# Tile 0 and tile 1 of a fused GLA and sliding-window layer: order of weight halves, attention pairs and gate work

### What does this kernel compute?

```python
shift, scale, gate = jnp.split(jax.nn.silu(c) @ w_ada + b_ada, 3, axis=-1)
h = rmsnorm(x, g_pre) * (1.0 + scale[:, None, :]) + shift[:, None, :]
proj = h @ w_in                      # gq, gk, gv, gg, ga, sq, sk, sv, sg
...
log_a = jax.nn.log_sigmoid((ga @ w_alpha + b_alpha)) / GLA_TAU
o_gla, S_new = gla_recurrence(q, k, v, log_a, S0)
o_gla = rmsnorm(o_gla, gla_norm_g).reshape(B, T, GLA_WIDTH) * jax.nn.silu(gg)
...
o_swa = sink_attention(qb, band(k), band(v), mask, swa_sinks)   # window of 2 chunks of 64
o_swa = o_swa.reshape(B, T, SWA_WIDTH) * jax.nn.silu(sg)
o = jnp.concatenate([o_gla, o_swa], axis=-1) @ w_out
y = x + gate[:, None, :] * rmsnorm(o, g_post)
```

### What was edited?

In tile 0 every product first takes all products that need the upper weight half, then those with the lower. In tiles 0 and 1 the splitting of the GLA pairs stands in front of the softmax. In tile 0 the gate work stands behind the GLA pairs and the lower half of the probabilities, the next tile's input stands behind the last weight splits, the ScalarE splits input unit 10 earlier, and the last unit of the gate weights passes through slot 1 instead of slot 3.

```diff
--- before.py
+++ after.py
@@ -51,7 +51,7 @@
 GATE_UNIT = 2 * D // UNIT
 UNITS = [("ada", i, slot) for i, slot in enumerate((7, 8, 9, 10, 12, 13, 14, 15))]
 UNITS += [("in", i, slot) for i, slot in enumerate((3, 4, 5, 6, 2, 1, 3, 4, 5, 6, 1, 3))]
-UNITS += [("ada", GATE_UNIT + i, slot) for i, slot in enumerate((4, 5, 6, 3))]
+UNITS += [("ada", GATE_UNIT + i, slot) for i, slot in enumerate((4, 5, 6, 1))]
 
 WO_LO = [2 * i + 2 for i in range(OUT_UNITS - 1)] + [2 * OUT_UNITS - 1]
 WO_HI = [0, 1] + [2 * i - 1 for i in range(2, OUT_UNITS)]
@@ -487,6 +487,17 @@
                                          stop=(c == KC - 1 and n == 2))
                 return last
 
+            def upper_first(out, operands, units):
+
+                pe.wait_ge(w_half, units)
+                for c in range(KC):
+                    for i in range(2):
+                        pe.matmul(out, *operands(c, i, 0), start=(c == 0 and i == 0), stop=False)
+                pe.wait_ge(w_split, units)
+                for c in range(KC):
+                    last = pe.matmul(out, *operands(c, 0, 1), start=False, stop=(c == KC - 1))
+                return last
+
             def modulation(wave):
 
                 for together in ((0, 1), (2, 3)) if wave == 1 else ((0, 1, 2, 3),):
@@ -592,7 +603,9 @@
                 def project(bank, width, col, done):
 
                     if c.first:
-                        pe.wait_ge(w_split, in_units_before[col])
+                        upper_first(bank[:, 0:width], lambda cc, i, j: (h(cc, i), (w_hi, w_lo)[j][:, cc, col:col + width]),
+                                    in_units_before[col]).then_inc(done, 1)
+                        return
                     split_product(bank[:, 0:width], h,
                                   lambda cc, i: (w_hi, w_lo)[i][:, cc, col:col + width]).then_inc(done, 1)
 
@@ -605,10 +618,12 @@
                 else:
                     pe.wait_ge(sem["at_d"], t)
                 for b in range(4):
-                    if c.first and b % 2 == 0:
-                        pe.wait_ge(w_split, b // 2 + 1)
-                    last = split_product(qk_ch[:, b, :],
-                                         lambda cc, i: (w_hi, w_lo)[i][:, cc, W_QK + b * P:W_QK + (b + 1) * P], h)
+                    cols = slice(W_QK + b * P, W_QK + (b + 1) * P)
+                    if c.first:
+                        last = upper_first(qk_ch[:, b, :], lambda cc, i, j: ((w_hi, w_lo)[j][:, cc, cols], h(cc, i)),
+                                           b // 2 + 1)
+                    else:
+                        last = split_product(qk_ch[:, b, :], lambda cc, i: (w_hi, w_lo)[i][:, cc, cols], h)
                 last.then_inc(sem["qk_mm"], 1)
                 if c.prev:
 
@@ -975,6 +990,17 @@
                 rsqrt_of(y_r[:, :], y_ln[:, :], y_ss[:, :], D * WSCALE * WSCALE, sem["y_lnd"], sem["y_rs"], n,
                          ln_scale[:, :])
 
+            def sg_exp(t):
+                act.wait_ge(sem["sg_mm"], t + 1)
+                act.wait_ge(sem["gg_x"], t + 1)
+                act.activation(etmp[:, :], bank7[:, :], ACT.Exp, scale=-DESCALE).then_inc(sem["sg_e"], 1)
+
+            def at_hi(t):
+                act.wait_ge(sem["a_masked"], t + 1)
+                act.activation(aT[0:64, 0, :, :, :], qk_d[0:64, :, :, :], ACT.Copy)
+                act.activation(aT[64:128, 0, :, :, 64:128], qk_d[64:128, :, :, 64:128], ACT.Copy)
+                act.activation(k_tok[:, 0, :, :], kt_ps, ACT.Copy).then_inc(sem["at_hi"], 1)
+
             def program(c):
                 t, par = c.t, c.par
                 if c.prev:
@@ -1015,7 +1041,7 @@
                 act.wait_ge(sem["gat_mm"], t + 1)
                 act.activation(gaT[0:2 * LOWRANK, :], gaT_ps, ACT.Copy).then_inc(sem["gat_ev"], 1)
                 if c.first:
-                    split_hi([("in", 8), ("in", 9)])
+                    split_hi([("in", 8), ("in", 9), ("in", 10)])
                 if c.prev:
                     act.wait_ge(sem["mix_swa"], t)
                     if not c.last:
@@ -1045,7 +1071,7 @@
                 if c.second:
                     split_hi([("out", 4), ("out", 5)])
                 if c.first:
-                    split_hi([("in", 10), ("in", 11)])
+                    split_hi([("in", 11)])
                 act.wait_ge(sem["bc_d"], t + 1)
                 if c.prev:
                     act.wait_ge(sem["a_mm"], t)
@@ -1062,9 +1088,10 @@
                 act.wait_ge(sem["gg_mm"], t + 1)
                 act.wait_ge(sem["pair_dma"], 48 * (t + 1))
                 act.activation(etmp[:, :], bank6[:, :], ACT.Exp, scale=-DESCALE).then_inc(sem["gg_e"], 1)
-                act.wait_ge(sem["sg_mm"], t + 1)
-                act.wait_ge(sem["gg_x"], t + 1)
-                act.activation(etmp[:, :], bank7[:, :], ACT.Exp, scale=-DESCALE).then_inc(sem["sg_e"], 1)
+                if not c.first:
+                    sg_exp(t)
+                if c.first or c.second:
+                    at_hi(t)
                 act.wait_ge(sem["m_neg"], t + 1)
                 if c.last:
                     act.wait_ge(sem["xt_mm"], 2)
@@ -1084,10 +1111,10 @@
                 else:
                     act.wait_ge(sem["h_dma"], 32)
                 act.activation(pair_tok[:, 0, :], late[:, 0:D], ACT.Copy).then_inc(sem["p_hi"], 1)
-                act.wait_ge(sem["a_masked"], t + 1)
-                act.activation(aT[0:64, 0, :, :, :], qk_d[0:64, :, :, :], ACT.Copy)
-                act.activation(aT[64:128, 0, :, :, 64:128], qk_d[64:128, :, :, 64:128], ACT.Copy)
-                act.activation(k_tok[:, 0, :, :], kt_ps, ACT.Copy).then_inc(sem["at_hi"], 1)
+                if c.first:
+                    sg_exp(t)
+                if not (c.first or c.second):
+                    at_hi(t)
 
             def sample():
 
@@ -1343,6 +1370,27 @@
                 dve.scalar_tensor_tensor(y_buf[buf], pairP[:, :], y_r[:, :], gate_row, ALU.mult, ALU.mult)\
                    .then_inc(sem["y_mul"], 1)
 
+            def p_lo(t):
+                dve.wait_ge(sem["p_hi"], t + 1)
+                dve.tensor_tensor(pair_tok[:, 1, :], late[:, 0:D], pair_tok[:, 0, :], ALU.subtract)\
+                   .then_inc(sem["p_lo"], 1)
+
+            def gg_gate(t):
+                dve.wait_ge(sem["gg_e"], t + 1)
+                dve.tensor_scalar(etmp[:, :], etmp[:, :], 1.0, None, ALU.add).then_inc(sem["gg_1"], 1)
+                dve.wait_ge(sem["gg_1"], t + 1)
+                dve.reciprocal(etmp[:, :], etmp[:, :]).then_inc(sem["gg_r"], 1)
+                dve.wait_ge(sem["gg_r"], t + 1)
+                dve.scalar_tensor_tensor(gates[:, 0:512], bank6[:, :], DESCALE, etmp[:, :], ALU.mult, ALU.mult)\
+                   .then_inc(sem["gg_x"], 1)
+
+            def at_lo(t):
+                dve.wait_ge(sem["at_hi"], t + 1)
+                dve.tensor_tensor(aT[0:64, 1, :, :, :], qk_d[0:64, :, :, :], aT[0:64, 0, :, :, :], ALU.subtract)
+                dve.tensor_tensor(aT[64:128, 1, :, :, 64:128], qk_d[64:128, :, :, 64:128],
+                                  aT[64:128, 0, :, :, 64:128], ALU.subtract)
+                dve.tensor_tensor(k_tok[:, 1, :, :], kt_ps, k_tok[:, 0, :, :], ALU.subtract).then_inc(sem["at_d"], 1)
+
             def program(c):
                 t, par = c.t, c.par
                 if c.prev and not c.last:
@@ -1401,8 +1449,6 @@
                 dve.tensor_tensor(q_pair[:, :, 1, :], heads_tok[:, 0:8, :], q_pair[:, :, 0, :], ALU.subtract)
                 dve.tensor_tensor(k_pair[:, :, 1, :, :], k_twice, k_pair[:, :, 0, :, :], ALU.subtract)\
                    .then_inc(sem["pair_lo"], 1)
-                if c.first:
-                    make_h(c)
                 if c.second:
                     split_lo([("out", 4), ("out", 5)])
 
@@ -1431,6 +1477,7 @@
                 dve.tensor_copy(fac_in[:, :, 5], bsum[:, :, P - 1]).then_inc(sem["fac_d"], 1)
                 if c.first:
                     split_lo([("in", 10), ("in", 11)])
+                    make_h(c)
                 dve.wait_ge(sem["qk_mm"], t + 1)
                 dve.wait_ge(sem["e_pos"], t + 1)
                 dve.scalar_tensor_tensor(q_d, qk_ch[:, 0:2, :], DESCALE * DK ** -0.5, q_d,
@@ -1459,14 +1506,8 @@
                 if c.second:
                     split_lo([("out", 6), ("out", 7)])
 
-                dve.wait_ge(sem["gg_e"], t + 1)
-                dve.tensor_scalar(etmp[:, :], etmp[:, :], 1.0, None, ALU.add).then_inc(sem["gg_1"], 1)
-                dve.wait_ge(sem["gg_1"], t + 1)
-                dve.reciprocal(etmp[:, :], etmp[:, :]).then_inc(sem["gg_r"], 1)
-                dve.wait_ge(sem["gg_r"], t + 1)
-                dve.scalar_tensor_tensor(gates[:, 0:512], bank6[:, :], DESCALE, etmp[:, :], ALU.mult, ALU.mult)\
-                   .then_inc(sem["gg_x"], 1)
-
+                if not c.first:
+                    gg_gate(t)
 
                 dve.wait_ge(sem["sc_mm"], t + 1)
                 if c.first:
@@ -1502,16 +1543,18 @@
```

(17 more changed lines are left out.)

### What does the profiler show before the change?

One profiled execution on the slowest core, in us unless ns is written; L12 is line 12 of the kernel. 1 busy time (PEld: TensorE's weight loads), 2 busy tenths in 40 slices (PEclk: granted clock), 3 DMA queues, 4 the chain that ended last, 5 costly groups with the idle time before them and its releaser, 6 DMA issues.

```text
span 1542.8 us, 31114 instructions
## 1 busy us (share of the span) xinstructions
PE 1494.3 (97%) x12204; PEld 872.7 (57%) x12204; DVE 1151.2 (75%) x2263; ACT 636.1 (41%) x1904; POOL 7.1 (0%) x17
## 2 busy tenths in 40 slices
PE   4789999999999999999999999999999999999996
PEld 3455556566555656655556566555656655565653
DVE  1889877777877777777777777887777788777784
ACT  2745443444434334444433434444344343433442
POOL 1000000000000000000000000000000000000000
PEclk9999999999999999999999999999999999999998
DMA  9982333323233332323333333333332323333233
GB/s 318 307 212 66 93 79 92 89 61 89 54 89 78 92 92 65 82 67 76 81 90 92 71 75 80 63 89 81 92 82 68 89 51 92 78 92 80 54 66 79
DMA packets 305388, 144.53 MB, mean 94 GB/s; under 512 B 266769, under 2 KB 291690, under 8 KB 305354
## 3 DMA queue, kind: packets, MB, share of 16 engines
q1 hardware_dynamic: 304768, 143.92, 38.7%
q10 hardware_dynamic: 586, 0.15, 0.0%
HBM read 63.08 MB, written 17.56 MB: 52 GB/s over the span
## 4 chain that ended last, share of the span: by engine, by line
PE 91%; DVE 4%; SPq 2%; DMA 1%; ACT 1%; issue 1%; ACTq 0%; DVEq 0%
PE bank L486 59%; PE pairP L486 20%; PE pairQ L548 2%; PE pairQ L673 2%; PE pairQ L565 2%; PE pairQ L553 1%; SPq L313 1%; PE pairQ L575 1%; DMA w_lo<-in_w_ada 1%; PE bank L651 1%; PE pairP L727 1%; PE bank L683 1%; PE bank L679 0%; DVE etmp L1465 0%; PE bank L684 0%
## 5 line engine op out<-in xcount | busy, mean ns | idle before, releaser
L486 PE MATMUL bank<-w_hi,hT 128*128 128x512 f16 (+1 forms) x2576 | 720.2, 360 | 6.1 <-DVE w_lo L1232 6.1
L486 PE MATMUL bank<-w_lo,hT 128*128 128x512 f16 (+2 forms) x1288 | 463.0, 360 | 0.0
L486 PEld LDWEIGHTS bank<-w_hi,hT 128*128 128x128 f16 x2576 | 252.7, 98 | 254.2 <-issue 9.3
L486 PE MATMUL pairP<-wo,late 128*128 128x512 f16 x1488 | 326.6, 379 | 0.0
L486 PEld LDWEIGHTS pairP<-wo,late 128*128 128x128 f16 x1488 | 143.1, 98 | 170.3
L486 PEld LDWEIGHTS bank<-w_lo,hT 128*128 128x128 f16 (+1 forms) x1288 | 126.5, 98 | 114.9 <-issue 1.4
L486 PE MATMUL bank<-hT,w_hi 128*128 128x128 f16 (+1 forms) x2112 | 181.0, 220 | 10.4 <-DVE k_tok L1514 5.9
L486 PE MATMUL bank<-hT,w_lo 128*128 128x128 f16 (+1 forms) x1056 | 179.0, 220 | 0.0
L486 PEld LDWEIGHTS bank<-hT,w_hi 128*128 128x128 f16 x2112 | 163.6, 99 | 18.8 <-issue 6.9
L1357 DVE SCALAR_TENSOR_TENSOR gates<-pairQ,o_r,gates 128x128 f32<-128x128 f32 x124 | 34.9, 345 | 108.8 <-ACT o_r L898 108.8
L1077 ACT ACTIVATE late<-pairQ,m_neg 128x128 f32<-128x128 f32 (+1 forms) x256 | 90.0, 375 | 58.1 <-DVE m_neg L1491 58.1
(11 more groups left out here) (300 smaller groups left out, 1944.8 us busy)
## 6 DMA issues: line engine op xcount, KB each, us to landing
x_in<-in_x_prompt SPq DMA_DIRECT2D x32, 512.0 KB, 3.5
x_res<-in_x_prompt SPq DMA_DIRECT2D x32, 512.0 KB, 4.2
out<-stage SPq DMA_DIRECT2D x32, 512.0 KB, 3.1
wo<-in_w_in SPq DMA_DIRECT2D x8, 1024.0 KB, 11.3
w_hi<-in_w_ada SPq DMA_DIRECT2D x4, 1024.0 KB, 9.1
w_lo<-in_w_ada SPq DMA_DIRECT2D x4, 1024.0 KB, 12.7
wo<-in_w_ada SPq DMA_DIRECT2D x4, 1024.0 KB, 7.7
late<-pair_tok SPq DMA_TRANSPOSE x160, 3.2
```

Source lines behind the costliest of these rows:

```text
L486: last = pe.matmul(out, a(c, i), b(c, j), start=(c == 0 and n == 0), stop=(c == KC - 1 and n == 2))
```

### How long did it take before?

| | before |
|---|---|
| runs, us | 1546.17, 1544.08, 1546.97; median 1546.17 |
| profiled execution: time, span | 1544.56 us, 1542.8 us |
| mean granted TensorE clock | 0.993 |
| busy: PE, PE weight loads, DVE, ACT | 97%, 57%, 75%, 41% |
| PE in the first three slices of 38.6 us, tenths | 4, 7, 8 |

### What was predicted before the run?

The matmul engine bounds the kernel, with only its waits at the head to win. 3.5 us at the start of tile 2 less 0.5 us for vector backlog gives 3.0 us: 1543.1 us, 8 in 10 between 1540.6 and 1546.7.

### Did it help?

The edit hardly moved the run time (-0.19%).

| | before | after |
|---|---|---|
| median of 20 runs, us | 1545.59 (1542.99 to 1547.21) | 1542.27 (1541.34 to 1543.77) |
| ratio, 95% interval | | 0.9981 [0.9975, 0.9988] |
| profiled execution: time, span | 1544.56, 1542.8 | 1542.23, 1540.5 |
| DVE, ACT busy, us | 1151.2, 636.1 | 1151.5, 633.9 |

The gain is small. No engine has less work. In the profiles the difference lies in tiles 0 and 1: tile 2 starts 2.5 us sooner (143.51 to 141.00 us), and the span is 2.3 us shorter. The profiled execution of the kernel before was itself 1.0 us under its median (1544.56 to 1545.59), so the two profiles show less than the medians.

The account below looks back on a forecast made before the run.

Parts of the forecast that it names:

- its main argument: Tiles 0 to 2: tile 1 starts 7.4 us sooner, mostly not kept; 3.0 us gained after the start of tile 2.
- Gate products on upper halves, two waits mostly gone: Tile 0, matmul engine: the waits of 1.98 and 3.67 us for lower weight halves should mostly go.
- Tile 1 starts near 86.4 us, 7.4 us sooner: End of tile 0: after scalar copies and vector subtractions, tile 1 starts near 86.4 us instead of 93.8.
- the masked pairs in front of them: End of tile 0: a_masked should fall near 83.4 us instead of 88.4, before copies of 1.4 and subtractions of 1.5 us.
- The vector engine's backlog: Both reciprocals still owed and about 4 us idle: next make_h starts near 101.5 us instead of 97.6.
- The wait inside tile 1, at the forget-gate transpose: Tile 1: the matmuls wait about 2.5 us at the forget-gate transpose.
- The further wait of 2 us before the last gate product: Tile 1: the matmuls wait about 2 us before the last gate product.
- the transpose of the next input leads the rest of tile 1: Tile 1: next input's lower half comes only 1.5 us sooner; the transpose behind it, 5.13 us, leads the rest.
- The pairs were to come 4.0 us sooner: Tile 1's GLA pairs: 1.5 us from the next input plus 2.5 us from the reciprocal no longer ahead, 4.0 us.
- The TensorE was to be free 2 to 4 us sooner: Before tile 2: the matmul engine is free about 2 to 4 us sooner, as new gaps can bring the lower clock back.
- The start of tile 2, forecast 3.5 us sooner: Start of tile 2: 3.5 us sooner, taken from pairs 4.0 us sooner and matmul engine 2 to 4 us sooner.
- The 0.5 us to be returned for later backlog: After the start of tile 2: 0.5 us of the 3.5 us goes back for the vector engine's backlog, leaving 3.0 us.
- The forecast's sum of all waits: Head of the kernel: matmul waits were summed to about 11.6 us with the small first wait of 0.48 us.

### Why was the prediction right in size, and which steps missed?

Against a measured change of 3.3 us (1545.59 to 1542.27), the forecast of about 3 us was right, and so was its main argument: tile 1 starts much sooner, most of that is given back, and what stays is won at the start of tile 2. That the number came so close is in part luck, as two of its terms missed in opposite directions (see "The size").

**The main cause.** Tile 2 starts when the TensorE is free and the GLA pairs of tile 1 are split. The change moved both. The pairs came at 139.9 us instead of 143.4, as they no longer stand behind the softmax and a reciprocal of 3.35 us. The TensorE ended its work on tile 1 1.1 us sooner in this profile (142.15 to 141.00), and 2.2 us sooner in the profile of the kernel that leaves out the early pairs of tile 1. With the early pairs of tile 1 alone the kernel took 1543.6 us against 1545.05 beside it, 1.45 us less, clear of the interval. With all of the change but these it took 1544.2 us, 0.8 us less, not clear of it; in its trace the TensorE was free 2.2 us sooner and then waited 2.21 us for the pairs. The two gains add up to 2.3 us. The intervals don't tell that from 3.3 us, but the traces show why both together can give more: each part alone leaves the other condition in the way.

**Gate products on upper halves, two waits mostly gone: right for the changed kernel, and worth nothing here.** The wait of 1.98 us went, and of 3.67 us there remained 0.24 and 1.52 us. Yet with upper halves first alone the kernel took 1544.6 against 1545.05 us (not clear of the interval), and the last product still waited 1.62 and 2.58 us. The changed kernel without them took 1542.5 us. The new order of the vector engine brings the lower halves sooner by itself.

**Tile 1 starts near 86.4 us, 7.4 us sooner: it came at 88.16, 5.7 us sooner.** The pairs of tile 0 were ready near 87.1 us, as the masked pairs in front of them came near 84.1 us, 0.7 us later than assumed. The forecast left out the last gate weights (a wait of 2.36 us on the TensorE) and the transpose of tile 1's input, for which the TensorE waited 0.88 us last.

**The vector engine's backlog: right in kind, undersized.** It was to start the next input near 101.5 us; it started at 102.59. The wait inside tile 1, at the forget-gate transpose, was put at 2.5 us and measured 3.42. The further wait of 2 us before the last gate product did not come. The price of that one wait was more than its length. The granted TensorE clock was 0.50 of full speed from 108 to 112 us, the level of 1.2 GHz, and 1.00 before the wait, 2.4 GHz (stretch, its length, busy us by engine, granted clock, DMA share, GB/s; first before, then after):

```profile
108.00:112.00 4.00, 4.00 (x50) 2.26 (x49) 3.97 (x9) 1.72 (x3) 0.00 (x0) 1.00 1.14 185
```

```profile
108.00:112.00 4.00, 4.00 (x26) 1.86 (x24) 3.93 (x11) 0.93 (x3) 0.00 (x0) 0.50 1.14 245
```

The stage from the forget-gate transpose to the second gate product took 11.7 us (106.72 to 118.39) against 8.9 before (110.51 to 119.37). In the kernel before, the low clock stood at the start of tile 1 instead, behind its wait of 4.58 us (0.50 from 94 to 96 us). The Trainium skill ("TensorE: Matmul & The Clock Gate", "Part 1: The HAM clock gate") says the clock is throttled by default and activity releases it; the trace agrees, with 1.00 again from 114 us. So the lead of 5.7 us at the start of tile 1 was 3.8 us at the forget-gate transpose and 1.0 us at the second gate product.

**The step that missed: the transpose of the next input leads the rest of tile 1.** It was to come 1.5 us sooner and carry the gain. The lower half in front of it came only 0.45 us sooner (106.93 to 106.48). The ScalarE's step that had waited for the transpose came 1.0 us sooner and waited for the vector engine instead (before, then after):

```profile
113.59 1.06 ACT L1023 ACTIVATE pair_tok<-gates 128x1024 f16<-128x1024 f32 x1 [2.23 <-DMA hT<-pair_tok]
```

```profile
112.59 1.06 ACT L1049 ACTIVATE pair_tok<-gates 128x1024 f16<-128x1024 f32 x1 [3.65 <-DVE gates L1437]
```

The pairs came in time, 1.1 us before they were needed. What set the start of tile 2 was the TensorE, without a wait from the forget-gate transpose (106.72 us) to 141.0, and in front of that the vector engine's queue (next input 102.59, value operand `vB` 106.3).

The transpose matters as a threat. With the gate work and the lower probabilities of tile 0 put back in their places of before, the vector engine started the next input 3.8 us sooner than in the changed kernel, and still the time was 1548.8 us. In its trace the upper half of the probabilities came 3.9 us later (88.38 to 92.25). The DMA queue requests the output weights, 4 MB, behind it, so they stood in front of the next input's transposes for longer. These landed 9.12 us after issue, against 5.13 in the kernel before, and a wait of 6.74 us grew in tile 1. With the output weights requested ahead of the probabilities, that kernel took 1544.5 us. The Trainium skill ("DMA: Bandwidth & Descriptors", "Queues, rings and completion order") says that each DMA engine consumes its queue's descriptors in ring order. The trace fits that: the loads were issued from 94.7 us, the transposes behind them from 106.5 us, the engines were busy until 115.5 us, and the last transpose landed at 117.3.

**The size.** The pairs were to come 4.0 us sooner, 1.5 from the transpose and 2.5 from the reciprocal; it was 3.4, about 1.0 and 2.4. The TensorE was to be free 2 to 4 us sooner; it was 1.1 us in this profile and 2.2 us in the one without the early pairs of tile 1. The start of tile 2, forecast 3.5 us sooner, came 2.5 us sooner in the profile. The 0.5 us to be returned for later backlog was not: 44.7 us from tile 2 to tile 3 in both (143.51 to 188.22, 141.00 to 185.72). The two misses nearly cancel. The forecast's sum of all waits is also off: 11.6 us is the sum without the small first wait, and with it the waits are 12.1 us.

**What stays open.** Within tile 0's part, the early pairs, the later input and the later gates were not timed one by one. That the late upper half of the probabilities is what delayed the loads is read from the traces and was not tried by itself. Nor is it shown that the DMA order is all of the 6.5 us between the changed kernel and the one with the gate work put back: 4.3 us came back.

### What carries over to other kernels?

Before an engine's wait is priced, ask which other condition opens the same gate a moment later: two conditions, moved alone, gave 0.8 us (not clear of the interval) and 1.45 us, and together 3.3. When work is moved on one engine, follow also what it releases on the DMA queue. With the gate work put back, a half of the probabilities that came 3.9 us later held 4 MB of weights back into the way of the next transposes, and the kernel took 1548.8 us instead of 1542.3, though the vector engine was ready for the next input 3.8 us sooner. A wait that is shortened may be filled by the next one in the same queue, so read the time at the start of the next stage, not the sum of the waits.

### What did the runs show of the hardware?

The low clock at the start of tile 0 lasts differently long. Before the first product both kernels waited 4.47 us; the granted clock was back near full at 46 us in the kernel before and at 48 us in the changed one. The same stretch (granted clock third from the end), before and after:

```profile
46.00:47.00 1.00, 1.00 (x20) 1.00 (x18) 1.00 (x1) 0.12 (x1) 0.00 (x0) 0.94 1.06 345
```

```profile
46.00:47.00 1.00, 1.00 (x12) 1.00 (x11) 1.00 (x3) 0.02 (x1) 0.00 (x0) 0.50 1.08 354
```

The first four products took 6.9 us (42.88 to 49.77) and 8.2 us (42.15 to 50.31). The new order of the products is not the reason: with upper halves first in the kernel before, tile 0's forget-gate transpose came at 57.66 us, against 57.83 before and 58.36 after. A single profile can thus hide or add a microsecond, and the medians decide.

The same wait is not always followed by the low clock. In the changed kernel the TensorE waited 2.55 us in front of the scores of tile 0, and the granted clock stayed at 1.00. In the kernel without the early pairs of tile 1 it waited the same 2.55 us there, and the clock was 0.51 from 80 to 82 us and 0.50 from 82 to 86. In the kernel before, a wait of 1.98 us was enough for 0.50 from 68 to 70 us. So how much of the gain in a pair of profiles is waits and how much is clock can't be read off them.
